# Order of a weight load, a weight rounding and two value copies in the first layer of a two-layer decoder trunk

**Profiler page.** One profiled execution on the slowest core, in us unless ns is written; L12 is line 12 of the kernel. 1 busy time (PEld: TensorE's weight loads), 2 busy tenths in 40 slices (PEclk: granted clock), 3 DMA queues, 4 the chain that ended last, 5 costly groups with the idle time before them and its releaser, 6 DMA issues.

```text
span 494.6 us, 6635 instructions; the slowest of 8 cores (486.5 to 494.6 us)
## 1 busy us (share of the span) xinstructions
PE 479.0 (97%) x2480; PEld 401.0 (81%) x2480; DVE 335.5 (68%) x540; ACT 299.6 (61%) x472; POOL 55.5 (11%) x39
## 2 busy tenths in 40 slices
PE   8997999999899999999999999999999999999995
PEld 7784899788698888888888888888877677678884
DVE  2695799837645365679544365668665998787895
ACT  4774678534472445573435686875447967658764
POOL 0000000044640000067810000000000000000000
PEclk9997999999999999999999999999999999999999
DMA  7942155100130003200236555535529778645481
GB/s 215 289 144 87 44 173 174 38 0 1 45 127 1 0 1 105 67 0 1 79 114 238 193 175 182 213 129 193 168 69 301 254 245 260 211 145 197 153 299 59
DMA packets 21362, 66.64 MB, mean 135 GB/s; under 512 B 4051, under 2 KB 4435, under 8 KB 20947
## 3 DMA queue, kind: packets, MB, share of 16 engines
q1 hardware_dynamic: 21187, 66.22, 41.5%
q10 hardware_dynamic: 144, 0.01, 0.0%
HBM read 65.69 MB, written 0.52 MB: 134 GB/s over the span
## 4 chain that ended last, share of the span: by engine, by line
PE 74%; DVE 8%; SPq 7%; ACT 5%; issue 3%; DMA 2%; DVEq 0%; ACTq 0%
PE Z L440 15%; PE Z L442 14%; PE Z L441 14%; PE S L418 4%; PE Z L461 3%; PE Z L462 3%; PE Z L463 3%; SPq L859 3%; PE S L597 2%; DVE w_lo L1371 2%; PE S L617 2%; ACT w_hi L897 2%; SPq L836 2%; PE S L761 1%; PE S L777 1%
## 5 line engine op out<-in xcount | busy, mean ns | idle before, releaser
L1371 DVE TENSOR_TENSOR w_lo<-w_raw,w_hi 128x1024 fp32r<-128x1024 f32 x107 | 128.2, 1229 | 46.0 <-ACT w_hi L897 45.8
L897 ACT ACTIVATE w_hi<-w_raw 128x1024 fp32r<-128x1024 f32 x107 | 109.0, 1055 | 36.3 <-DMA w_raw<-in_a_in 16.5
L440 PE MATMUL Z<-w_hi,XS 128*128 128x512 f32 x192 | 78.6, 409 | 2.5 <-ACT VP L1005 2.0
L442 PE MATMUL Z<-w_hi,XS 128*128 128x512 f32 x192 | 75.0, 391 | 0.0
L441 PE MATMUL Z<-w_lo,XS 128*128 128x512 f32 x192 | 74.9, 390 | 0.0
L1993 POOL TENSOR_TENSOR E<-E,T 128x512 f32<-128x512 f32 x14 | 23.2, 1656 | 189.1 <-ACT E L1017 188.7
L440 PEld LDWEIGHTS Z<-w_hi,XS 128*128 128x128 f32 x192 | 36.2, 188 | 9.7 <-ACT VP L1005 2.4
L442 PEld LDWEIGHTS Z<-w_hi,XS 128*128 128x128 f32 x192 | 36.0, 188 | 7.8
L441 PEld LDWEIGHTS Z<-w_lo,XS 128*128 128x128 f32 x192 | 36.2, 188 | 6.5 <-issue 0.2
L440 PE MATMUL Z<-w_hi,MHI 128*128 128x512 f32 x64 | 28.0, 438 | 1.1 <-DVE w_lo L1371 1.1
L1498 DVE TENSOR_TENSOR E<-CW 128x512 f32<-128x512 f32 x28 | 26.0, 970 | 0.0
(11 more groups left out here) (303 smaller groups left out, 1066.5 us busy)
## 6 DMA issues: line engine op xcount, KB each, us to landing
w_raw<-in_a_in SPq DMA_DIRECT2D x39, 512.0 KB, 3.9
w_raw<-in_b_in SPq DMA_DIRECT2D x24, 512.0 KB, 4.5
w_raw<-in_mem_kv SPq DMA_DIRECT2D x16, 512.0 KB, 4.6
w_raw<-in_a_out SPq DMA_DIRECT2D x12, 512.0 KB, 4.1
w_raw<-in_b_out SPq DMA_DIRECT2D x12, 512.0 KB, 4.7
x_raw<-in_x SPq DMA_DIRECT2D x7, 512.0 KB, 14.1
w_raw<-in_kv SPq DMA_DIRECT2D x4, 512.0 KB, 6.3
MT<-in_memt SPq DMA_DIRECT2D x1, 1024.0 KB, 4.8
```

Source lines behind the costliest of these rows:

```text
L440: mm(bank(j), hi(k), wh, start=(n == 0), stop=False)
L442: ins = mm(bank(j), lo(k), wh, start=False, stop=end)
L897: A(w_hi[slot(u)][:, :, :], w_raw[slot(u)][:, :, :], ACT.Copy).then_inc(s_w_hi, 1)
L1371: TT(w_lo[slot(u)][:, :, :], w_raw[slot(u)][:, :, :], w_hi[slot(u)][:, :, :].bitcast(F32), ALU.subtract)\
```

**Starting point.**

| what | value |
|---|---|
| time, three runs | 496.62, 497.25, 498.4 us; median 497.25 us |
| profiled execution, slowest core (core 5) | span 494.6 us; no separate time was taken for this execution |
| spans of the other cores | 486.5 to 494.0 us |
| TensorE busy / VectorE / ScalarE / GpSimd | 97% / 68% / 61% / 11% |
| weight and constant loads | 66.64 MB per core, mean 135 GB/s |
| TensorE's granted clock, mean | 0.992 on core 5 |

**Computes.**

```python
h = x
for layer in range(2):
    xn = rms_norm(h, pre_norm_g[layer]); mem_n = rms_norm(mem, mem_norm_g[layer])
    if layer == 0:
        q_pre, f_pre, i_in, g_main, mq, g_mem = split_cols(xn @ a_w_in, A_IN_SPLITS)
        o_main = hgrn2_mixer(q_pre, f_pre, i_in, lb, a_out_norm_g) * silu(g_main)
        #   f = lb + (1-lb) sigmoid(f_pre);  S_t = diag(f_t) S_{t-1} + (1-f_t) i_t^T;  o_t = S_t^T silu(q_t)
        o_mem = memory_attention(mq, mem_n, w_mem_kv[0]) * silu(g_mem)
    else:
        ...            # sliding-window attention on a shared K/V, and memory attention
    y = concat(o_main, o_mem) @ w_out[layer]
    h = h + rms_norm(y, post_norm_g[layer])
```

**Patch.** Five edits. (1) The load of unit 6 is issued ahead of the 15 constant loads, and unit 7 is the first load behind them. (2) ScalarE rounds unit 7 behind the norm's scales and the first exponential, and VectorE takes its low part behind the first clamp. (3) VectorE scales head 0's gate and head 1's before it waits for the constants and makes the masks. (4) Unit 15 is rounded right behind unit 14. (5) In the first half of the heads, the copies of values jobs 2 and 3 stand ahead of decay levels 3 and 4.

```diff
@@ SyncE
             load(4)
             load(5)
+            load(6)
             sp.wait_ge(s_zero, 1)
...
-            for u in range(6, len(UNITS)):
+            for u in range(7, len(UNITS)):
@@ ScalarE
                 f_read(A(FE[0][:, half * HALF:(half + 1) * HALF], f_bank(0, half), ACT.Copy), 0, half)
-            w_high(7, 8)
             act.wait_ge(s_set, 2)
             token_rms(0)
             token_rms(1)
...
                 f_exp(4 * b)
+                if b == 0:
+                    w_high(7, 8)
                 f_sigmoid(4 * b)
...
-                    w_high(8 + 2 * i, 9 + 2 * i)
+                    w_high(8 + 2 * i, 16 if i == 3 else 9 + 2 * i)
                     f_decay(h)
...
                     q_sigmoid(1)
-                    w_high(15, 16)
                     kd_copy(2)
...
                 w_high(16 + 8 * b, 18 + 8 * b)
+                if b == 0:
+                    v_copy(0, 2)
+                    v_copy(0, 3)
                 level(b, 3)
                 level(b, 4)
-                v_copy(b, 2)
-                v_copy(b, 3)
+                if b:
+                    v_copy(1, 2)
+                    v_copy(1, 3)
@@ VectorE
-            w_low(4, 8)
+            w_low(4, 7)
...
+            for half in range(2):
+                c = slice(half * HALF, (half + 1) * HALF)
+                dve.wait_ge(s_r, half + 1)
+                TT(FE[0][:, c], FE[0][:, c], R[:, c], ALU.mult).then_inc(s_head_scaled, 1)
+            f_scale(1)
             dve.wait_ge(s_const, 16 * N_CONST)
             COPY(flip[:, ::-1], ident[:, :]).then_inc(s_flip, 1)
             for w in range(2):
                 steps.add(COPY(level_mask[:, w], level_f[w][:, :, :]))
             steps.wait()
             nc.vector.memset(CP[:, 0:1], 1.0)
-            for half in range(2):
-                ...
-            f_scale(1)
             dve.wait_ge(s_lb_exp, 1)
...
                 clamp(FE[0][:, :], s_fe, 4 * b + 1, s_fclamp)
+                if b == 0:
+                    w_low(7, 8)
...
                     f_sums(h)
-                    w_low(8 + 2 * i, 9 + 2 * i)
+                    w_low(8 + 2 * i, 16 if i == 3 else 9 + 2 * i)
...
                     q_gate(1)
-                    w_low(15, 16)
                     q_scale(2)
```

More of the change, by code:

```diff
@@ L1577, in _ @@
             nc.vector.memset(CP[:, 0:1], 1.0)
-            for half in range(2):
-                c = slice(half * HALF, (half + 1) * HALF)
-                dve.wait_ge(s_r, half + 1)
-                TT(FE[0][:, c], FE[0][:, c], R[:, c], ALU.mult).then_inc(s_head_scaled, 1)
-            f_scale(1)
             dve.wait_ge(s_lb_exp, 1)
```

**Forecast.** TensorE was taken as the bound nearly everywhere; core 2, gaining 2.0 and about 0.5 us, would end last, moving the slowest core from 494.6 to 491.1 us and the time from 497.25 to about 493.7, taken as 493.2 us (range 489.8 to 495.6).

**Effect.** Run time went down by 0.93%.

| | before | after |
|---|---|---|
| time, median of six runs | 497.18 us (496.25 to 499.08) | 491.52 us (489.89 to 493.7) |
| ratio | | 0.9907, 95% interval 0.9883 to 0.9932 |
| profiled execution, slowest core's span | 494.6 us (core 5) | 491.9 us (core 6; time 493.7 us) |
| spans of the eight cores | 486.5 to 494.6 us | 484.2 to 491.9 us |

The time fell by 5.7 us. In some executions the cores of one die are granted a lower clock and take longer: a median here is over all executions of a kernel, and a ratio with its interval, and whatever is called comparable, leaves these out.

The account below looks back on a forecast made before the run.

Parts of the forecast that it names:

- The value copies at 2.00 us: TensorE's wait at the bank that the value copies free late, behind two decay levels: 2.00 us would go.
- Unit 15 at 0.46 us: TensorE's wait before unit 15: the new order would remove its 0.46 us.
- The head's wait on core 5, 3.49 us and about 2 us of clock: Line 486, ScalarE behind unit 6's load: 3.49 us of wait and 2 us of lowered clock in the sums would go.
- the slowest core does not gain all that: Core 5 gains 8 us, but core 2, without the line 486 wait, only 2.0 and about 0.5, ending near 491.1 us.
- The half microsecond: Whole time: about 493.7 us taken as 493.2 us, as the core drawing the late first load differs from run to run.
- Unit 7 late on ScalarE, the way to the other side: Ahead of the first sigmoid: unit 7 5 us late delays the gate chain, time about 499 us; slower had chance 0.03.

**Why the prediction was right, and which of its terms were too small.**

**The outcome and its main cause.** The forecast was 493.2 us in a range of 489.8 to 495.6 us; measured were 491.52 us, 5.7 us less than before, ratio 0.9907. The main cause is that TensorE no longer waits for the value copies, which ScalarE made behind two decay levels: 2.0 us on every core, and on some cores half the clock behind it. On a second chip the kernel with all edits took 497.61 us and the one with these two copies put back 501.56 us, so 3.95 us of its 4.6 us came from them; the copies alone made the kernel before faster by 0.6% (ratio 0.9942, interval 0.9915 to 0.9968). On the first chip no single edit was run. Its two traces show that every core gained at least 3.0 us in the stretch from the sums of the squares to the state product that ends the first four heads' values, which holds the copies and unit 15; on the second chip the copies alone shortened this stretch by 2.3 us.

**The value copies at 2.00 us: right in kind, too small.** The prediction took the listed wait as the whole price and put nothing for the clock behind it. TensorE's granted clock also fell behind it on cores 1 and 7 before the change (0.74 over 120 to 124 us, 0.84 over 124 to 128 us), with products starting 0.43 us apart in place of 0.23 us. Over the stretch from the sums to the state product these cores took 99.3 us, others with the same wait and the full clock 97.6 to 97.7 us: 1.6 us more. Even at the full clock the copies alone shorten this stretch by 2.3 us, from 97.6 to 95.3 us, not by 2.0 us.

**Unit 15 at 0.46 us: somewhat too small.** The stretch took 95.3 us with the copies alone and 94.6 us with all edits, 0.7 us less; unit 15's rounding was not moved by itself, so this holds the other edits too. It matters most beside the head edits (unit 6's load, unit 7's rounding and the early scaling of heads 0 and 1): with these three alone TensorE waited 1.0 to 1.1 us at unit 15 on all cores, since unit 7's rounding had been put into the gate chain, and that kernel was no faster (ratio 1.0022, 0.9984 to 1.0059).

**The head's wait on core 5, 3.49 us and about 2 us of clock: the wait right, the clock too small.** Core 5 waited at the sums because ScalarE stood behind unit 6's load; then it ran at half the clock (0.50 granted from 44 to 50 us). After the change it starts the sums with no wait, and they take 1.88 us, not 3.75 us. From its first product with real weights (7.3 us before, 6.4 us after) to the state product (144.9 us and 134.7 us) it takes 128.3 us, not 137.6 us: 9.3 us less, where the prediction summed 8. Of this 3.4 us lies ahead of the first sum. From there to the state product it took 100.5 us and now takes 94.6 us, 5.9 us less; cores that kept the full clock took 97.6 us before, so about 2.9 us was the price of the half clock. With unit 6's load put back behind the constants the wait came back on three cores, up to 2.0 us, and no core waits there in any of the five traces with this load ahead of the constants, so it is the load's place that removes the wait.

**That the slowest core does not gain all that: right in kind, and the size was too small for the time.** The prediction said that core 2, held up by its first weights, has no wait at the sums and would gain about 2.5 us, so that the time moves by some 4 us and not by 8. Before, core 2 took 132.8 us from its first product with real weights to the state product; after, cores 0 and 6, which started as late as it did (10.0 and 9.9 us; core 2 at 10.1 us), took 130.1 and 130.3 us, 2.5 to 2.7 us less. They are now the slowest, with 489.0 and 491.9 us. But the median moved by 5.7 us, 1.7 us more than forecast. The two traces show where more can come from: from the sums to the state product every core gained at least 3.0 us, 4.6 us where the half clock stood behind the value wait, and the two cores that ended last before had the wait at the sums. How much each of these gave in the median stays open, since only one execution before the change was profiled. The half microsecond that the prediction took off for runs in which other cores come last had no row behind it.

**Unit 7 late on ScalarE, the way to the other side: did not happen.** On core 5 unit 7 is rounded at 45.56 us without a wait, because the scales and an exponential were put ahead of it. When unit 6's load alone was moved and ScalarE still took unit 7 ahead of the scales, it waited for unit 7 on four cores, for 1.0 to 2.54 us, and on the one with 2.54 us TensorE waited a further 1.32 us at the values' units; that kernel gained nothing (ratio 0.9999, 0.9971 to 1.0027).

**What stays open.** How much of the 5.7 us on the first chip is the head's: in its trace two cores of eight had that wait above 3 us, and they were the two slowest (494.0 and 494.6 us), but the kernels with single edits ran only on the second chip, where the slowest cores are mostly those with the longest stretches at a lowered clock. There the head edits without the rest show no gain, and unit 6's load on top of the rest none that can be told.

**What to carry to other kernels.**

Price a wait by its core: a wait that all cores have comes off the time in full, one that only some have comes off only where such a core ends last, so read the waits of every core and not of the slowest alone. Add to a TensorE wait the slower products behind it, and look on all cores whether the granted clock fell, because the same wait costs more on some. When something is moved into a chain to free another engine, look at the last item of that chain: here unit 15 had to move too.

**What the runs showed of the hardware.**

A single TensorE wait of 2.0 us between dense products was followed by half the clock on cores 1 and 7 and by the full clock on the other six of the same execution (before the change). The Trainium skill, "TensorE: Matmul & The Clock Gate", Part 1, says that the clock is throttled by default and that activity releases it; the trace agrees in kind, with 0.74 and 0.84 granted on core 1 over the 8 us in which the wait ends, and the cost there was 1.6 us on top of the 2.0 us.

The first weights came so late on some cores that TensorE waited 3.8 us for them (core 2 before) or 3.2 and 3.4 us (cores 6 and 0 after), and 0.3 to 0.6 us on the cores that waited least. Which cores waited long changed between the two traces, though no edit touches this load. Behind it the clock was at half until about 16 us (0.50 granted on core 6 from 12 to 16 us, 1.00 on core 2, which had waited 0.4 us). After the change cores 0 and 6 reached the state product 4.8 and 4.9 us after core 2, and ended 4.8 and 7.7 us after it: this makes up most of the spread between 484.2 and 491.9 us.

On the second chip all cores, and cores 4 to 7 most, had stretches with a granted clock of 0.81 with TensorE busy throughout (core 7 with all edits, 288 to 292 us); in the two traces of the first chip the only stretches below the full clock are at half of it, behind idle time. The kernel before took 502.8 us there in place of 497.2 us; that these stretches are the cause was not tested.
